# First transfers reordered, two weight splits moved from GpSimd to VectorE, in a two-layer encoder on eight cores

## The edit

The first pair of input tiles is now the first transfer, then the eight columns of gains of layer 0, then the first weights; the other columns of the vectors follow in two transfers after the third weights. ScalarE and VectorE split the first input tile before the first weights. The low halves of weights 1 and 2 are made by VectorE, those of GpSimd fall away. TensorE's sums of the input stand after the first piece of job 2 instead of after the last piece of job 1; the spread of the factors and the first head sums stand two pieces and one piece later.

```diff
--- before.py
+++ after.py
@@ -285,8 +285,9 @@
 
         picked, own_ready, own_made, r_own_made, kv_gained = (
             ctx.enter_context(nc.semaphore(n)) for n in ("picked", "own_ready", "own_made", "r_own_made", "kv_gained"))
-        const_in, vec_set, tables_in, eps_set, y_out = (
-            ctx.enter_context(nc.semaphore(n)) for n in ("const_in", "vec_set", "tables_in", "eps_set", "y_out"))
+        const_in, gains_set, vec_set, tables_in, eps_set, y_out = (
+            ctx.enter_context(nc.semaphore(n)) for n in ("const_in", "gains_set", "vec_set", "tables_in", "eps_set",
+                                                         "y_out"))
         x_in = [ctx.enter_context(nc.semaphore(f"x_in{n}")) for n in range(KT // 2)]
 
         def factor_shape(columns):
@@ -432,17 +433,20 @@
                 sp.dma_start(h[:, 2 * n:2 * n + 2, :], x[:, 2 * n:2 * n + 2, :]).then_inc(x_in[n], 16)
 
             for l in range(DEPTH):
-                w_in_load(l, 0)
                 if l == 0:
 
-                    sp.dma_start(vc[:], vec).then_inc(vec_set, 16)
+                    gains = slice(V_ATTN, V_ATTN + KT)
                     residual(0)
+                    sp.dma_start(vc[:, 0, gains], vec[:, 0, gains]).then_inc(gains_set, 16)
+                    w_in_load(l, 0)
                     residual(1)
                     w_in_load(l, 1)
                     residual(2)
                     residual(3)
                     w_in_load(l, 2)
                     sp.dma_start(mat[:], mats).then_inc(const_in, 16)
+                    sp.dma_start(vc[:, 0, KT:N_VEC], vec[:, 0, KT:N_VEC]).then_inc(vec_set, 16)
+                    sp.dma_start(vc[:, 1, :], vec[:, 1, :]).then_inc(vec_set, 16)
                     for to, of in ((flags, flags_of), (cos_sin, tables), (cos_sin_own, tables_own),
                                    (sin_from, sines_from), (valid, valid_of), (p_own, p_win)):
                         sp.dma_start(to[:], of).then_inc(tables_in, 16)
@@ -451,6 +455,8 @@
                     for r in range(5):
                         swap(r)
                         w_in_load(l, 7 + r)
+                else:
+                    w_in_load(l, 0)
                 for g in range(12 if l == 0 else 1, N_QKV + N_MIX):
                     w_in_load(l, g)
                 for m in range(8):
@@ -658,9 +664,9 @@
 
 
                     between = {
-                        (1, 7): input_sums,
-                        (2, 1): lambda: factor_spread(l, F_IN, "C", T),
-                        (2, 6): lambda: head_sums(l, 0), (3, 0): lambda: head_sums(l, 1),
+                        (2, 0): input_sums,
+                        (2, 3): lambda: factor_spread(l, F_IN, "C", T),
+                        (2, 7): lambda: head_sums(l, 0), (3, 0): lambda: head_sums(l, 1),
                         (3, 2): lambda: head_spread(l, 0), (3, 4): lambda: head_spread(l, 1),
                         (7, 1): first_scores, (7, 3): lambda: turn_v(l)}
                     for r in (2, 3, 4):
@@ -915,21 +921,21 @@
 
                 if l == 0:
 
-                    w_high(l)
-                    act.wait_ge(vec_set, 16)
+                    act.wait_ge(gains_set, 16)
                     for t in range(KT):
                         act.wait_ge(x_in[t // 2], 16)
                         nc.scalar.activation(in_hi[:, t, :], h[:, t, :], ACT.Copy,
                                              scale=vc[:, l, V_ATTN + t:V_ATTN + t + 1]).then_inc(in_hi_made.sem, 1)
-                        if t == 3 or t == 7:
+                        if t == 0 or t == 3 or t == 7:
                             w_high(l)
+                        if t == 1:
+                            square_in(l, 0)
                         if t == 5:
-                            square_in(l, 0)
                             square_in(l, 1)
-                        if t == 6:
                             square_in(l, 2)
                     for t in range(3, KT):
                         square_in(l, t)
+                    act.wait_ge(vec_set, 32)
                     w_high(l)
                     factor_root(l, F_IN, "C", D_MODEL, T)
                     copy_factors(l, F_IN, "C", r_in[:])
@@ -1134,24 +1140,9 @@
 
         @block.gpsimd
         def _(pool):
-            for e in (*lo_made.values(), summed, z_cos, h_next[0], in_sum[1]):
+            for e in (summed, z_cos, h_next[0], in_sum[1]):
                 e.open(pool)
             nc.gpsimd.memset(eps[:], EPS).then_inc(eps_set, 1)
-
-            ahead = [0]
-
-            def w_low(l):
-
-                g = ahead[0]
-                if l or g == JOBS:
-                    return
-                ahead[0] += 1
-                (s, k), n, i = slot_of(g), weight_tiles_of(g) * P, g % PARTS
-                pool.wait_ge(hi_made[s].sem, hi_made[s].done(l, k))
-                nc.gpsimd.tensor_tensor(w_lo[i][:].rearrange("p k n -> p (k n)")[:, 0:n],
-                                        raw[ring_of(l, s, k)][:, 0:n],
-                                        w_hi[i][:].rearrange("p k n -> p (k n)")[:, 0:n].bitcast(F32),
-                                        ALU.subtract).then_inc(lo_made[s].sem, 1)
 
             def z_cosine(l, r):
                 n, table = z_cols(l, r), cos_sin_own if l and r else cos_sin
@@ -1171,11 +1162,7 @@
             for l in range(DEPTH):
                 n_own = W[l]
                 if l == 0:
-
-                    ahead[0] += 1
-                    w_low(l)
-                    pool.wait_ge(lo_made["A"].sem, lo_made["A"].done(0, 0))
-                    w_low(l)
+                    pool.wait_ge(vec_set, 32)
                 pool.wait_ge(tables_in, 96)
                 if l == 0:
                     for r in range(5):
@@ -1231,7 +1218,7 @@
 
         @block.vector
         def _(dve):
-            for e in (*emptied.values(), in_lo_made, f_inverted, f_widened, z_scaled, z_sin, z_roped, z_lo,
+            for e in (*emptied.values(), *lo_made.values(), in_lo_made, f_inverted, f_widened, z_scaled, z_sin, z_roped, z_lo,
                       v_lo, padded, gated, mid_gated, left, right, mixed, topped, neg_topped, inverted, normed,
                       pt_lo_made, o_out, scaled, added, *up_filled, *up_left, *up_right, act_lo_made,
                       mix_lo_made, p_gated, h_done, h_summed, h_next[1], in_sum[0], product):
@@ -1452,14 +1439,19 @@
 
                 if l == 0:
 
-                    low((hi_made["A"], lo_made["A"]), (l, 0), w_lo[0][:].rearrange("p k n -> p (k n)")[:, 0:KT * P],
-                        raw[0][:, 0:KT * P], w_hi[0][:].rearrange("p k n -> p (k n)")[:, 0:KT * P])
-                    dve.wait_ge(vec_set, 16)
+                    dve.wait_ge(gains_set, 16)
                     for t in range(KT):
                         low(in_made, (l, t), in_lo[:, t, :], h[:, t, :], in_hi[:, t, :],
                             vc[:, l, V_ATTN + t:V_ATTN + t + 1])
-                    for k in range(len(IN_ADDED[l][0])):
+                        if t == 0:
+                            w_low(l, 0)
+                        if t == 5:
+                            w_low(l, 1)
+                    add_in(l, 0)
+                    w_low(l, 2)
+                    for k in range(1, len(IN_ADDED[l][0])):
                         add_in(l, k)
+                    dve.wait_ge(vec_set, 32)
                     dve.wait_ge(tables_in, 96)
                     factor_inverse(l, F_IN, T)
                     w_low(l, 3)
```

## The computation

```python
a = rmsnorm(h, attn_norm_g[i])      # h / sqrt(mean(h*h) + eps) * gain
z = a @ w_in[i]                     # 1024 -> 2304 columns
q, k, v, gb, gc, u = jnp.split(z, SPLITS, axis=-1)
q = apply_axial_rope(rmsnorm(q, q_norm_g[i]), cos, sin)
k = apply_axial_rope(rmsnorm(k, k_norm_g[i]), cos, sin)
o_attn = bidir_gqa(q, k, v)
o_conv = gb * dwconv3(gc * u, mix_conv_w[i])
h = h + concat(rmsnorm(o_attn), rmsnorm(o_conv)) @ w_out[i]
# then a gated convolutional MLP (2816 wide) and a gated per-layer embedding
```

## The kernel as it stood

| | before |
|---|---|
| median of 3 runs | 889.99 us (889.74 to 890.45) |
| the profiled execution's own time | 889.74 us |
| span of its slowest core | 888.0 us |
| busy: TensorE, VectorE, ScalarE, GpSimd | 96%, 63%, 38%, 6% |
| chain that ended last | TensorE 80%, VectorE 13%, ScalarE 3%, DMA 1% |
| TensorE busy, 0 to 11.2 us | 0.02 us |
| TensorE busy, 25.5 to 31 us | 4.09 us, granted clock 0.84 |
| TensorE busy, 66 to 90 us | 19.25 us, granted clock 0.86 |

### Profiler output for the unedited kernel

How to read it: one execution, slowest core, us unless ns; L and a number is a source line. 1 busy time by engine, 2 the same in 40 slices (tenths; PEclk the granted TensorE clock), 3 DMA queues, 4 the chain that set the end, 5 groups by cost and what they waited for, 6 DMA issues and landing times.

```text
span 888.0 us, 12173 instructions; the slowest of 8 cores (882.7 to 888.0 us)
## 1 busy us (share of the span) xinstructions
PE 854.5 (96%) x4676; PEld 723.0 (81%) x4676; DVE 557.9 (63%) x1046; ACT 334.9 (38%) x580; POOL 52.7 (6%) x47
## 2 busy tenths in 40 slices
PE   4997999989999999999999999999999989999998
PEld 3776877778888888888888888887767889999998
DVE  4568899988967777542577776433456864643521
ACT  5335556664444444221344443322223463211310
POOL 2021010020000000000000000000130010000000
PEclk9998999999999999999999999999999998999999
DMA  8233011113322323332133334422039736998961
GB/s 269 73 111 107 25 48 48 48 48 119 96 72 94 95 96 116 128 112 70 52 100 99 106 109 134 138 72 72 25 122 301 218 119 214 280 331 265 317 206 68
DMA packets 31401, 113.75 MB, mean 128 GB/s; under 512 B 4976, under 2 KB 5360, under 8 KB 31088
## 3 DMA queue, kind: packets, MB, share of 16 engines
q1 hardware_dynamic: 31344, 112.98, 40.1%
HBM read 111.22 MB, written 0.44 MB: 126 GB/s over the span
## 4 chain that ended last, share of the span: by engine, by line
PE 80%; DVE 13%; ACT 3%; issue 2%; DMA 1%; SPq 0%; POOL 0%; DVEq 0%; ACTq 0%
PE psA L509 10%; PE psB L509 9%; PE psA L499 9%; PE psA L501 9%; PE psA L500 9%; PE psB L499 9%; PE psB L501 9%; PE psB L500 9%; DVE top L1539 2%; DVE pt_lo L1556 2%; DVE w_lo L1257 1%; DMA h<-in_x 1%; PE psD L805 1%; PE psC L805 1%; PE psC L556 1%
## 5 line engine op out<-in xcount | busy, mean ns | idle before, releaser
L843 ACT CAST w_hi<-raw 128x1024 fp32r<-128x1024 f32 (+1 forms) x94 | 103.1, 1097 | 120.8 <-PE psA L501 69.4
L499 PE MATMUL psA<-in_hi,w_hi 128*128 128x512 f32 x280 | 114.8, 410 | 11.8 <-DVE in_lo L1246 11.8
L1257 DVE TENSOR_TENSOR w_lo<-raw,w_hi 128x1024 fp32r<-128x1024 f32 (+1 forms) x91 | 118.3, 1301 | 4.8 <-ACT w_hi L843 4.5
L499 PE MATMUL psB<-in_hi,w_hi 128*128 128x512 f32 x280 | 112.9, 403 | 0.0
L501 PE MATMUL psA<-in_hi,w_lo 128*128 128x512 f32 x280 | 110.9, 396 | 0.0
L500 PE MATMUL psA<-in_lo,w_hi 128*128 128x512 f32 x280 | 110.6, 395 | 0.0
L501 PE MATMUL psB<-in_hi,w_lo 128*128 128x512 f32 x280 | 109.3, 390 | 0.0
L500 PE MATMUL psB<-in_lo,w_hi 128*128 128x512 f32 x280 | 109.1, 390 | 0.0
L1087 ACT ACTIVATE mix<-mix,vc 128x512 f32<-128x512 f32 (+1 forms) x88 | 48.9, 555 | 138.4 <-DVE mix L1292 81.4
L499 PEld LDWEIGHTS psA<-in_hi,w_hi 128*128 128x128 f32 x280 | 53.9, 193 | 23.4 <-issue 11.9
L501 PEld LDWEIGHTS psA<-in_hi,w_lo 128*128 128x128 f32 x280 | 53.4, 191 | 11.7
(11 more groups left out here) (233 smaller groups left out, 1445.6 us busy)
## 6 DMA issues: line engine op xcount, KB each, us to landing
raw<-in_w_up SPq DMA_DIRECT2D x88, 512.0 KB, 3.6
raw<-in_w_down SPq DMA_DIRECT2D x32, 704.0 KB, 5.2
raw<-in_w_in SPq DMA_DIRECT2D x36, 512.0 KB, 5.2
raw<-in_w_out SPq DMA_DIRECT2D x16, 512.0 KB, 3.9
raw<-in_w_gate SPq DMA_DIRECT2D x16, 512.0 KB, 6.5
h<-in_x SPq DMA_DIRECT2D x4, 512.0 KB, 9.7
mix<-in_w_proj SPq DMA_DIRECT2D x2, 1024.0 KB, 7.1
mix<-mix SPq DMA_DIRECT2D x20, 64.0 KB, 2.0
```

Source lines behind the costliest of these rows:

```text
L499: nc.tensor.matmul(out, hi_w, hi, start=first, stop=False)
L843: nc.scalar.copy(w_hi[g % PARTS][:].rearrange("p k n -> p (k n)")[:, 0:n], raw[ring_of(l, s, k)][:, 0:n]).then_inc(hi_made[s].sem, 1)
L1257: nc.vector.tensor_tensor(w_lo[i][:].rearrange("p k n -> p (k n)")[:, 0:n], raw[ring_of(l, s, k)][:, 0:n], w_hi[i][:].rearrange("p k n -> ...
```

## Expected

The prediction took TensorE, busy 96% of the span, as the bound, with the gain set by VectorE's chain before the attention: 2 to 3.3 us, likeliest 2.8. It forecast 887.2 us, 8 in 10 between 885.2 and 889.0.

## Timing with the edit

New time over old: 0.9958, so close to no change.

The median of eight executions of the changed kernel is 886.92 us, that of eight of the kernel before 889.59 us. In some executions, whatever the kernel, two or more cores run at a lower granted clock and the time is some 10 us or more longer: the ratio leaves out the three of the changed kernel (923 to 998 us) and the one of the kernel before (924 us), without which the medians are 885.63 and 889.43 us. The ratio is 0.9958 with a 95% interval of 0.9946 to 0.997, so the changed kernel is faster by 0.42% (0.30% to 0.54%), some 3.7 us. The likeliest time of the prediction was 887.2 us.

What follows compares the result with a forecast made beforehand.

Steps and rivals of the forecast that it cites:

- larger part: Sum of squares: without GpSimd's subtraction beside a VectorE addition, some 2 us come free, one more from three input splits.
- the work that it takes over: VectorE's two added subtractions: about 2.4 us, 1.2 each, but partly in idle gaps.
- 1.5 to 2 us and about 25.2 us: Input's sums: expected 1.5 to 2 us earlier, at about 25.2 instead of 27.02 us.
- Three matmuls ahead of the sums: Three matmuls of job 2 before the input's sums: TensorE no longer idles 1.4 us there.
- the low clock behind the wait: After the sums: factor's spread no longer at the lower clock; with the removed wait, 3 to 4 us for TensorE.
- what VectorE's own chain gains: VectorE's chain to the first attention scores: sets the whole gain, 2 to 3.3 us, likeliest 2.8.
- the row factors: Row factors after the input's sums: 2 to 3 us gained from earlier sums and no TensorE idling or lower clock.
- The first transfers: Start: input split early, weights last, landing at 8.5 to 9.5; first matmul at 10.8 to 11.7 us, counted as nothing.
- the vectors out of the way: First transfers: 170 KB of vectors leave the path of the later input pairs, worth about 0.5 us.
- a lead of TensorE: Before the attention: TensorE waits 4.6 us for VectorE; a lead beyond VectorE's only lengthens that wait.
- The way to no gain that was feared: Start: weights after 9.5 us, two extra transfers delay tables, VectorE's chain up to 1 us later, 891.0 us; slower 0.06.

## Review

### Why the prediction was right, and where it missed

The forecast was 887.2 us, 2.8 us less. The ratio is 0.9958 (0.9946 to 0.997), some 3.7 us less; the median of all eight executions is 886.92 us, and 885.63 us without the three that took 923 us or more. The direction and the main cause were as argued; several terms were off in size, and one step, on whose chain sets the gain, was wrong.

**The main cause** is that GpSimd no longer subtracts beside VectorE. Before, its second subtraction of 2.56 us ran beside one VectorE addition of 2.69 us that takes 0.69 us alone, and its first made one split of the input take 1.3 to 2.1 us instead of 0.75 on seven of eight cores. With only the two low halves moved to VectorE, the squares of the input are added up 5.9 us after job 1 (the second block of output columns) begins instead of 7.0, TensorE's wait at their sums falls from 1.4 to 0.3 us, no core loses its clock behind it (TensorE's clock does not fall to the lower of its two levels), and the slowest of four cores is 2.7 us faster (884.8 against 887.5 us). With both low halves given back to GpSimd in the changed kernel, the long addition is back and the time is 888.0 us against 885.63. The counter-test holds too: one GpSimd subtraction whose result nobody reads, put into the changed kernel, makes the additions end 1.4 us later and brings back a wait of 1.2 us. The prediction's "larger part" was this one. The Trainium skill says so as well, in "GPSIMD Engine Reference", section 8, Key points: GpSimd shares its SBUF interfaces (SBUF is the memory that the engines work from) with VectorE and contends with VectorE instructions that have two SBUF inputs. By that rule, this trace agrees: 2.69 us against 0.69. Beside the idle subtraction, though, two such instructions kept their 1.22 and 0.69 us, and only the third was slowed (2.27).

**VectorE pays little for the work that it takes over.** Two subtractions of 1.22 us came to it, and its last addition still ends 1.48 us earlier (27.25 to 25.77 us, mean of the cores), while job 1 begins 0.62 us earlier. The prediction had 1.5 to 2 us and about 25.2 us, so this came out just below its range. The same elements took GpSimd 2.4 to 2.6 us.

**Three matmuls ahead of the sums** fill part of TensorE's wait, as foreseen, but they are the smaller part. Alone they bring the kernel from 889.71 to 888.33 us. With the sums back at their old place in the changed kernel, it takes 0.6 us more between the last addition and the first attention scores, and the time was 886.4 us against 885.63.

**The clock was taken for a fact of every core, and is one of half of them.** The prediction read the low clock behind the wait from the slowest core. In the profiled execution four of eight cores lost it, and those take 53.4 us from the last addition to `v_lo`, the low half of the values and VectorE's last operation before the first attention scores, where the others take 51.8. So the cores gained unevenly: `v_lo` came 1.6 to 2.1 us earlier on three of those that had kept their clock (3.5 on the fourth, whose first matmul had been late) and 3.2 to 3.9 us on those that had lost it, 2.90 on average. The time follows the slowest core: over many executions the mean of the cores gained 3.0 us and the slowest one 3.6 us. That 0.6 us is most of what lies between the forecast 2.8 and 3.7 us. The parts also overlap here. From the beginning of job 1 to `v_lo`, the new place of the sums alone saves 1.4 us and the moved subtractions alone 1.8 us, but the whole change 2.3 us and not 3.1: either part alone keeps every clock up, so each single gain holds the same 0.8 us (1.6 us on half of the cores).

**The gain was said to be what VectorE's own chain gains, and the row factors (1/rms, spread over the partitions) were given 2 to 3 us.** They moved by 1.4 us (31.43 to 30.07), `v_lo` by 2.90. The step that failed is that VectorE's chain was taken to start at these factors, apart from TensorE. It hangs on TensorE: the sums over the heads' squares stand behind the pieces of job 2, and they came 2.20 us earlier although they now stand one piece (three matmuls, 0.7 us) later. In all profiled kernels and on all cores `v_lo` starts 57.0 to 57.1 us after job 1 begins, plus some 0.3 us and TensorE's wait at the input's sums where there is one, plus 1.6 us where the clock fell behind it. So the gain is TensorE's wait and clock, and an earlier job 1, and VectorE follows.

**The first transfers were counted as nothing, and the vectors out of the way as 0.5 us.** The first weights began to be split at 7.4 to 8.8 us and not at 8.5 to 9.5, so the first matmul came at 10.43 us on average (11.01 before), earlier than the 10.8 to 11.7 foreseen, and job 1 began 0.62 us earlier. But with the old order put back into the changed kernel `v_lo` starts at 77.0 us against 76.94 and the kernel took 886.15 us against 885.63, within the scatter of both. The 0.5 us are not there to be seen; what makes job 1 begin earlier stays open, as it varies by over 2 us between cores. With only the low halves moved it began at 20.39 us, as before (20.41).

**That a lead of TensorE only lengthens its later wait** was not put to the test: the wait of 4.6 us before the attention was the same in all kernels, as no run gave TensorE a lead over VectorE. What `v_lo` gained was still there later: in the profiled executions the same operation of layer 1 starts 1.7 to 4.7 us earlier, core by core, 3.4 on average, and the cores end 2.3 us earlier on average. The way to no gain that was feared, through late tables, did not come.

### What to carry to other kernels

Before giving GpSimd work to unburden VectorE, look at what VectorE does at that time: a two-input subtraction that costs it 1.22 us itself cost it 2.0 us when GpSimd did it alongside. Read a wait of TensorE together with the granted clock behind it, and on every core: the time is that of the slowest core, and here that was mostly one with a lower clock. When several parts of a change each remove the same cost that is either there or not, such as a fall of the clock, measure each alone and each taken back; the sum of the single gains says too much.

### What the runs showed of the hardware that was not expected

A gap of TensorE of 1.2 to 1.4 us at the sums, followed by eight matmuls of 2 columns, was followed by the lower clock (1.2 GHz) on 7 of 15 cores (4 of 7 in the kernel before, 3 of 8 with the idle subtraction), and a gap of 0.8 us or less there on none of 49 (one of the kernel before, eight each of the changed kernel and of the five others). The same program, with the same wait, falls on either side, and it costs a core about 1.6 us; what decides it is not shown. The length of the gap is not all: earlier in the traces ten gaps of 1.2 to 1.6 us between matmuls of 512 columns (15 to 18 us from the start) cost no core its clock, and the two above them, of 2.0 and 2.2 us, were both followed by the lower one.

The Trainium skill has the lower level as the default state, which activity releases ("TensorE: Matmul & The Clock Gate", What's actually happening). The trace of the kernel before agrees at its start: the first matmuls begin 0.43 us apart, later ones 0.23 us.

GpSimd and VectorE held each other up in turn, and the traces show when. In all 32 cases in which GpSimd asked for its subtraction among VectorE's additions, it ended 2.25 to 2.31 us after VectorE's running instruction had ended, however long it had been waiting, and the next VectorE instruction ended 0.55 us after GpSimd. In the run with the idle subtraction VectorE had instructions back to back, and two with two inputs, 1.22 and 0.69 us, ran through unslowed while GpSimd waited up to 2.4 us; GpSimd went ahead in the first pause of VectorE, and so its record is 4.1 to 4.6 us long. In the kernel before, a pause of 0.12 us between two additions was enough. So the cost falls on the first two-input instruction after a pause: 2.69 us when it comes 0.12 us behind GpSimd's turn, 2.27 us when it comes 0.54 us behind. Whether VectorE work without any pause would keep GpSimd out for longer was not tried.
